# Mixture of experts: first two tiles' rows by one-hot products of 512 columns, last two tiles placed by one-hot products

## The edit

`TAIL = 2`: the last two tiles of a layer are kept in `Ytail`, 128 rows, copied by VectorE (first) and ScalarE (second), and one product of 128 rows for each bank places both; only the tiles before them are scattered. The sums of the loaded rows are turned into a bank before that product, where they came after it. The rows of the first tile are picked with the one-hot matrix as the weights and 512 columns of the rows moving, copied to `X0` and turned; those of the second tile are picked likewise into `X`, in place of a gather. TensorE multiplies 512 constant columns by the identity twice into a bank that nobody reads at that time. The turning of the last modulation moves behind the first pick.

```diff
+TAIL = 2
 # PE, before the tiles
-                turn_modulation(BATCHES.index(LATE_MODS[layer]))
                 freed(pe, "rt", layer)
+                for _ in range(2):
+                    mm(psum[UP_BANK][:, :], ident, con[:, 0:HALF], start=True, stop=True)
                 freed(pe, "cum", layer)
...
-                pe.wait_ge(picked, layer + 1)
-                for k in range(KD):
-                    a, m = k // 4, k % 4
+                def pick_rows(ps, n):
+                    pe.wait_ge(picked, 2 * layer + n + 1)
                     for i in range(NT):
-                        ins = mm(psum[ROWS_BANK][:, P * m + CAP * a : P * m + CAP * a + CAP], h_rows[:, a, i, P * m : P * m + P],
-                                 mo["pick"][:, i, :], start=i == 0, stop=i == NT - 1)
+                        for a in range(2):
+                            ins = mm(ps[CAP * a : CAP * a + CAP, :], mo["pick"][:, i, :], h_rows[:, a, i, :], start=i == 0, stop=i == NT - 1)
+                    ins.then_inc(sems["rows_picked"], 1)
+                pick_rows(psum[ROWS_BANK], 0)
+                turn_modulation(BATCHES.index(LATE_MODS[layer]))
+                pe.wait_ge(first_rows, 2 * layer + 1)
+                for m in range(4):
+                    ins = nc.tensor.transpose(psum[ROWS_BANK][:, P * m : P * m + P], mo["X0"][:, P * m : P * m + P], ident)
                 ins.then_inc(sems["rows_full"], 2)
...
                 ins.then_inc(full_of("slots", layer), 1)
-                freed(pe, "slots", layer)
-                freed(pe, "adt", BATCHES.index(LATE_MODS[layer]))
+                pick_rows(psum[PICK_BANK], 1)
 # PE, after the tiles
-                place_tile(0)
-                place_tile(1)
-                for k in range(KD):
-                    if k + 2 < KD:
-                        place_tile(k + 2)
+                def add_chosen(k):
+                    ps = open_bank("yt", layer, k)
                     for i in range(NT):
                         pe.wait_ge(summed, NT * layer + i + 1)
-                        ins = mm(bank("yt", layer, k)[:, P * i : P * i + P], chosen_rows[1][:, i, P * k : P * k + P], ident, start=False, stop=i == NT - 1)
-                    ins.then_inc(full_of("yt", layer, k), 1)
+                        mm(ps[:, P * i : P * i + P], chosen_rows[1][:, i, P * k : P * k + P], ident, start=i == 0, stop=False)
+                add_chosen(0)
+                add_chosen(1)
+                pe.wait_ge(sems["y_ready"], end + 1)
+                for k in range(KD):
+                    mm(bank("yt", layer, k)[:, 0:T], mo["Ytail"][:, P * k : P * k + P], mo["scat"],
+                       start=False, stop=True).then_inc(full_of("yt", layer, k), 1)
+                    if k + 2 < KD:
+                        add_chosen(k + 2)
 # DVE, routing: the second tile's one-hot matrix
+                    V.tensor_tensor(second[n], mo["in_slot"][:, rows, 0:CAP], hit[:, :, 1:2].to_broadcast([P, NT, CAP]), ALU.mult)
...
+                dve.wait_ge(loops[layer]["rows_picked"], 1)
+                V.tensor_tensor(mo["pick"], second[0], second[1], ALU.add).then_inc(picked, 1)
 # ACT, before and after the tiles
+                act.wait_ge(sems["rows_picked"], 1)
+                nc.scalar.activation(mo["X0"], psum[ROWS_BANK][:, :], ACT.Copy).then_inc(first_rows, 1)
+                act.wait_ge(sems["rows_picked"], 2)
+                nc.scalar.activation(mo["X"], psum[PICK_BANK][:, :], ACT.Copy).then_inc(first_rows, 1)
...
+                scale_rows(0)
+                turned_rows(end + 2)
+                scale_rows(1)
+                scale_rows(2)
+                act.wait_ge(sems["down_full"], end + 2)
+                for side in range(2):
+                    ins = nc.scalar.activation(mo["Ytail"][CAP : P, HALF * side : HALF * side + HALF],
+                                               psum[DOWN_BANK][CAP * side : CAP * side + CAP, :], ACT.Copy)
+                ins.then_inc(sems["y_ready"], 1)
 # POOL: no gather for the second tile; one more behind the last scatter
-                gather(idx[:, 1:2])
...
+                pool.wait_ge(sems["hS_ready"], tiles)
+                gather(idx[:, COLS - 1 : COLS])
                 pool.wait_ge(sems["rows_stored"], all_stored)
```

More of the change, by code:

```diff
@@ L224 @@
     ("mid0", P), ("inc0", P), ("mid1", P), ("inc1", P), ("last0", P), ("last1", P),
-    ("fold", FOLD), ("upto", P), ("slot_ids", P), ("to_less", 2 * NT), ("token_less", NT), ("before", NE * (NE + 1)), ("piece", 1),
+    ("fold", FOLD), ("upto", P), ("iota128", P), ("to_less", 2 * NT), ("token_less", NT), ("before", NE * (NE + 1)), ("piece", 1),
     ("cosc", 2 * 64), ("sinc", 2 * 64), ("cosd", 2 * 32), ("sind", 2 * 32),
@@ L247, in take @@
         self.at[name] = (bank, self.used[bank])
-GATE_BANK, UP_BANK, ROWS_BANK, DOWN_BANK, HIDT_BANK, SPARE_BANK = 0, 1, 2, 4, 6, 7
-YT_BANKS = (SPARE_BANK, 3, 5, ROWS_BANK, GATE_BANK, UP_BANK, HIDT_BANK, DOWN_BANK)
+GATE_BANK, UP_BANK, ROWS_BANK, PICK_BANK, DOWN_BANK, TURN_BANK, HIDT_BANK, SPARE_BANK = 0, 1, 2, 3, 4, 5, 6, 7
+YT_BANKS = (SPARE_BANK, PICK_BANK, TURN_BANK, ROWS_BANK, GATE_BANK, UP_BANK, HIDT_BANK, DOWN_BANK)
 SCAN_GROUPS = {"decays": ("b01", "b23", "kT", "rl"), "products": ("sc", "U0", "U1", "U2", "U3"), "outputs": ("o",)}
@@ L307, in plan_banks @@
         banks.take("cum", layer, bank=HIDT_BANK)
-        banks.take("adt", BATCHES.index(LATE_MODS[layer]), bank=DOWN_BANK)
+        banks.take("adt", BATCHES.index(LATE_MODS[layer]), bank=TURN_BANK)
         banks.take("slots", layer, bank=SPARE_BANK)
@@ L389, in trunk_kernel @@
                      ("place", (2, NT * NE)), ("pp", (NE + 1, NE)), ("hit", (NT, COLS)),
-                     ("in_tile", (2 * NT, 2 * COLS)), ("put1", (NT, P))], c_flat, KD * T)
-        mo["pick"] = mo["put1"][:, :, 0:CAP]
-        mo |= carve([("X", (HALF,)), ("in_slot_end", (2 * NT * P - HALF,)), ("hS", (KD // 2, P)), ("Y", (HALF,))], c_flat, KD * T)
+                     ("in_tile", (2 * NT, 2 * COLS)), ("pick", (NT, CAP)), ("X0", (HALF,))], c_flat, KD * T)
+        mo["put1"] = mo["X0"][:, 0 : NT * P].rearrange("p (i n) -> p i n", i=NT)
+        mo |= carve([("X", (HALF,)), ("in_slot_end", (2 * NT * P - HALF,)), ("hS", (KD // 2, P)), ("Y", (HALF,)), ("Ytail", (D,))], c_flat, KD * T)
         mo |= carve([("sg", (WIDE,)), ("hid", (WIDE,)), ("hidT", (NF // 2, P))], h_flat, KD * T)
@@ L423, in trunk_kernel @@
         cleared, weighed, scaled_rows, summed = sem("cleared"), sem("weighed"), sem("scaled_rows"), sem("summed")
-        picked = sem("picked")
+        picked, first_rows = sem("picked"), sem("first_rows")
         route_max, route_exp, assigned, slots_known, table_ready, idx_ready = (
             sem("route_max"), sem("route_exp"), sem("assigned"), sem("slots_known"), sem("table_ready"), sem("idx_ready"))
-        loop_names = ("gate_half", "up_half", "down_half", "idx_copied", "to_copied", "gathered", "rows_full", "hS_ready", "gate_full", "up_full", "sg_ready", "hid_ready", "hidT_full",
+        loop_names = ("gate_half", "up_half", "down_half", "idx_copied", "to_copied", "gathered", "rows_full", "rows_picked", "hS_ready", "gate_full", "up_full", "sg_ready", "hid_ready", "hidT_full",
                       "hidT_ready", "down_full", "y_ready", "rows_stored", "back0", "back1", "back2")
@@ L678, in set_up @@
                 nc.gpsimd.memset(mo["prime"][:, 0:1], 0.0).then_inc(sems["y_ready"], 1)
+                pool.dma_start(mo["prime"][0:1, 1:2], consts_d[0:1, 0:1]).then_inc(sems["gathered"], 16)
             def experts(layer):
@@ L697, in experts @@
                 pool.wait_ge(sems["rows_stored"], 16 * NT)
-                gather(idx[:, 1:2])
                 pool.wait_ge(rows_clear, 16 * DEPTH * 2 * NT)
-                last = first_tile(pool, NE + 1)
+                last, tiles = first_tile(pool, NE + 1), first_tile(pool, NE)
                 all_stored = pool.value_load(mo["firsti"][0:1, NE + 2 :].bitcast(mybir.dt.int32), min_val=16, max_val=16 * (TILES + NT))
@@ L717, in experts @@
                                             oob_is_err=False).then_inc(sems["rows_stored"], 16)
+                pool.wait_ge(idx_ready, layer + 1)
+                pool.wait_ge(sems["hS_ready"], tiles)
+                gather(idx[:, COLS - 1 : COLS])
                 pool.wait_ge(idx_ready, layer + 1)
@@ L875, in experts, with gate, turned_rows @@
                 act.wait_ge(sems["rows_stored"], 16 * NT)
-                with act.Fori(0, first_tile(act, NE)) as tile:
-                    g = tile + 1
-                    act.wait_ge(sems["gate_full"], g)
+                def gate(tile):
+                    act.wait_ge(sems["gate_full"], tile)
                     nc.scalar.activation(mo["sg"], psum[GATE_BANK][:, 0:WIDE], ACT.Silu).then_inc(sems["sg_ready"], 1)
-                    act.wait_ge(sems["hidT_full"], g)
+                def turned_rows(tile):
+                    act.wait_ge(sems["hidT_full"], tile)
@@ L883, in experts, with scale_rows @@
```

(67 more changed lines are left out.)

## The program it belongs to

```python
# per layer l
lat = lat + m_lat[2] * o_lat                     # the mixer's output, gated
lat = lat + m_lat[5] * hier_moe(modulate(rms_norm(lat, norm2_g[l]), m_lat[3], m_lat[4]), *mp)

def hier_moe(h, ...):
    idx, wts = ...                               # top group, then its top-2 experts
    a = jnp.einsum('td,edf->tef', t, w_gate)
    u = jnp.einsum('td,edf->tef', t, w_up)
    hid = jax.nn.silu(a) * u * gates[..., None]  # gates: 0 but for the two chosen experts
    y = jnp.einsum('tef,efd->td', hid, w_down)
```

## Baseline

| what | before |
|---|---|
| median of 3 runs | 1165.9 us (1163.53 to 1168.39) |
| profiled execution: its own time | 1167.84 us |
| profiled execution: its span | 1166.0 us |
| TensorE (PE) busy | 1092.2 us, 94% |
| VectorE (DVE) busy | 394.2 us, 34% |
| ScalarE (ACT) busy | 227.0 us, 19% |
| GpSimd (POOL) busy | 134.9 us, 12% |
| chain of waits: share of PE | 80% |
| chain, layer 0: last scattered tile's products end | 623.28 us |
| chain, layer 0: its scatter (`y_rows<-cT`) | 625.27 to 631.80 us |
| chain, layer 0: rows back (`arena<-y_rows`) | 632.91 to 638.50 us |
| chain, layer 0: first product of the end (L1946) | 641.84 us |
| chain, layer 1: the same product | 1145.15 us |

### Its profile

How to read it: one execution, slowest core, us unless ns; L and a number is a source line. 1 busy time by engine, 2 the same in 40 slices (tenths; PEclk the granted TensorE clock), 3 DMA queues, 4 the chain that set the end, 5 groups by cost and what they waited for, 6 DMA issues and landing times.

```text
span 1166.0 us, 15909 instructions
## 1 busy us (share of the span) xinstructions
PE 1092.2 (94%) x6030; PEld 605.8 (52%) x6030; DVE 394.2 (34%) x962; ACT 227.0 (19%) x533; POOL 134.9 (12%) x226
## 2 busy tenths in 40 slices
PE   5999999999999999999997899999999999999997
PEld 1355545446456754555543544456657555555544
DVE  5323243443654511111111464554735211111113
ACT  2311200433124100000001232334543000000010
POOL 0000201010100112221122100000000122212220
PEclk9999999999999799999999589999998899999997
DMA  9843837361838969999999513222059999999972
GB/s 368 337 189 144 324 117 298 144 228 71 349 166 337 421 250 417 417 418 417 418 419 372 228 51 130 79 84 73 1 214 420 418 416 417 417 418 417 418 300 100
DMA packets 47119, 327.14 MB, mean 281 GB/s; under 512 B 7656, under 2 KB 9064, under 8 KB 16848
## 3 DMA queue, kind: packets, MB, share of 16 engines
q1 hardware_dynamic: 36000, 296.05, 62.3%
q0 software_dynamic: 11056, 30.21, 6.9%
HBM read 312.02 MB, written 21.76 MB: 286 GB/s over the span
## 4 chain that ended last, share of the span: by engine, by line
PE 80%; DMA 8%; DVE 4%; ACT 3%; SPq 3%; issue 1%; POOL 0%; DVEq 0%; POOLq 0%; ACTq 0%
PE bank L1918 19%; PE bank L1841 14%; PE bank L1934 10%; PE bank L1833 9%; PE bank L2130 7%; DMA ring<-in_proj 3%; DMA arena<-in_moe 2%; PE bank L1868 2%; PE bank L1955 2%; PE bank L1946 2%; PE bank L1751 2%; PE bank L1876 2%; SPq L634 2%; DMA arena<-y_rows 1%; PE bank L2052 1%
## 5 line engine op out<-in xcount | busy, mean ns | idle before, releaser
L1918 PE MATMUL bank<-arena,cT 128*64 128x256 f32 x1664 | 188.5, 385 | 2.2 <-DVE arena L1443 1.6
L1841 PE MATMUL bank<-ring,hT 128*128 128x512 f32 x384 | 170.7, 600 | 4.3 <-ACT hT L812 3.0
L1918 PEld LDWEIGHTS bank<-arena,cT 128*64 128x64 f32 x1664 | 122.0, 139 | 74.3 <-issue 18.5
L1841 PEld LDWEIGHTS bank<-ring,hT 128*128 128x128 f32 x384 | 72.6, 193 | 91.5 <-issue 88.3
L1934 PE MATMUL bank<-arena,hT 128*64 128x512 f32 x416 | 95.4, 599 | 12.6 <-ACT hT L883 12.3
L1833 PE MATMUL bank<-hT,ring 128*128 128x384 f32 x320 | 104.8, 488 | 0.0
L1494 DVE TENSOR_TENSOR hT<-bank,hT 128x256 f32<-128x256 f32 x38 | 16.1, 425 | 235.3 <-PE bank L1918 235.3
L2130 PE MATMUL bank<-cT,ring 128*128 128x384 f32 x256 | 85.3, 490 | 0.7 <-DMA ring<-in_proj 0.7
L1918 PE MATMUL bank<-ring,cT 128*64 128x256 f32 x768 | 85.0, 379 | 0.0
L1833 PEld LDWEIGHTS bank<-hT,ring 128*128 128x128 f32 x320 | 60.6, 190 | 44.6 <-issue 4.1
L1499 DVE COPY cT<-bank 128x512 f32<-128x512 f32 x38 | 26.3, 692 | 140.6 <-PE bank L1934 140.6
(11 more groups left out here) (310 smaller groups left out, 1154.5 us busy)
## 6 DMA issues: line engine op xcount, KB each, us to landing
arena<-in_moe SPq DMA_DIRECT2D x132, 1024.0 KB, 25.3
ring<-in_proj SPq DMA_DIRECT2D x41, 2048.0 KB, 10.6
ring<-in_moe SPq DMA_DIRECT2D x60, 1024.0 KB, 28.4
y_rows<-cT POOLq DMA_DIRECT2D x12, 512.0 KB, 8.0
arena<-y_rows POOLq DMA_DIRECT2D x12, 512.0 KB, 6.5
h_rows<-hT POOLq DMA_DIRECT2D x6, 512.0 KB, 12.1
arena<-in_hyconst SPq DMA_DIRECT2D x1, 1792.0 KB, 11.8
xT<-in_x SPq DMA_DIRECT2D x1, 1536.0 KB, 8.1
```

Source lines behind the costliest of these rows:

```text
L1841: ins = mm(ps[:, :], src[:, k, P * i : P * i + P], w[:, k, :], start=k == 0, stop=k == KD - 1)
L1918: ins = mm(psum[kind][CAP * side : CAP * side + CAP, 0:WIDE], rows, w[:, k, WIDE * side : WIDE * side + WIDE], start=k == 0, stop=k == KD - 1)
```

## A guess before measuring

The prediction took TensorE, at a halved clock, to bound the kernel where the change acts. Savings of 4 + 14 + 11 = 29 us, shaded to 26, gave 1140 us, between 1122 and 1157.

## On the chip

Change in run time: -2.4%.

The changed kernel took 1139.3 us (median of 4 runs, 1135.75 to 1141.22) where the kernel before, on the same chip, took 1167.1 us (the three executions of the table before and a fourth): 27.8 us less, a ratio of 0.9762 with a 95% interval of 0.9726 to 0.9799. The profiled execution after has a span of 1136.2 us.

What follows compares the result with a forecast made beforehand.

Steps and rivals of the forecast that it cites:

- The ends gain because the idle stretch ahead of them goes and the clock stays up: Layer ends: clock stays up without idle stretch; layer 1's 18 us become about 10, layer 0's 25 about 12.
- Eight idle microseconds ahead of the placing in layer 1: End of layer 1: the last tile ends near 1137 and the placing starts at 1145, after eight idle microseconds.
- The last scatter comes one tile earlier, so the sums are ready in time and only the copy of the last tile is waited for: End of layer 1: last scatter 12 us earlier, only the last tile's copy, about 2 us, waited for; 6 saved.
- Contention delays layer 0's last tile by 2.5 us, and the next layer's first projections lose 4 us to the clock: End of layer 0: rows beside last weights cost about 2.5 us; clock drop may cost first projections some 4 us.
- The start saves 2 us per layer, if the constant products hold the clock up: Start of the experts: first tile some 4.5 us earlier if clock holds; weighed at 2 us per layer, 4 in all.
- The sum of 29, shaded to 26 us: Whole kernel: start 4, end of layer 1 14, end of layer 0 11; sum 29, shaded to 26, giving 1140 us.

## Afterwards

### Why the number was right and its main reason only in part

The main cause of the 27.8 us is that the products at the end of each layer run at full clock, where they ran at half. In layer 0 the placing (the eight one-hot products with the turning of the sums) took 23.3 us at clock 0.50 (1.2 GHz) and takes 10.3 us at 1.00 (2.4 GHz). With dummy products that kept TensorE busy through the waits of the kernel before, and no wait made shorter, the clock stayed up there, that placing took 13.9 us, and the kernel 14.8 us less. So some 9.4 of the 13 us are the clock, and some 3.5 the form of the products: at full clock a bank takes 1.32 us with placing products of 128 rows (two tiles at once) and 1.70 with 64.

The clock falls in the changed kernel too. Two things are shown to bring it back, or up, for the placing:

- In the profiled execution it fell earlier, in the last tile (0.57 from 632 to 636, 0.59 from 1117 to 1121), behind the waits for weights and ScalarE, and was back while that tile's down products ran. The placing found it at 1.00.
- The form. With placing products of 128 rows (64 of them zero) in the kernel before, and nothing else changed, the same wait and the same fall (at 641) were followed by a rise (by 648, early in the placing), and the kernel took 1148.1 us instead of 1167.0: 18.9 us less, of which some 6 are the shorter banks themselves (16 banks by 0.38 us, an estimate). In the changed kernel without its constant products the clock fell right ahead of layer 0's placing and was back within it. With 64 rows, in the kernel before, it stayed at 0.50 though TensorE was busy for 18 of 18 us; and with 64 rows put back into a variant of the changed kernel whose clock falls right ahead of the placing, the end of layer 0 stayed at 0.50 and took 46.7 us instead of 35.0.

Not shown is how the 27.8 us divide between these two: the changed kernel as it stands was not run with 64-row placing, and the same 64-row products did not pull down a clock that was up.

The Trainium skill, on its page "TensorE: Matmul & The Clock Gate", Part 1, says that the gate is set by how busy the engine has been recently. The trace agrees for the fall, which comes in the idle wait; for the rise it does not, as long as busy means the records' share, which was 18.00 of 18 us at 0.50. That share hides lost time: at 0.50 a bank took 3.15 us with 64 rows and 2.56 with 128, for the same columns. Whether the lost time or the rows keep the clock down is open.

Point by point:

- *The ends gain because the idle stretch ahead of them goes and the clock stays up* (8 us in layer 1, most of 11 in layer 0). This is the step that failed in its mechanism. The idle time did not go: TensorE still waits 1.8 + 2.3 + 2.0 us in the last tile and behind it in layer 0, and the clock still falls. It is back before the placing begins, and so the placing runs at full clock as forecast, by another way. The size was about right: the ends became 10.8 and 11.2 us shorter, where 11 and 14 were forecast. That another way gave nearly the forecast size is in part luck.
- *Eight idle microseconds ahead of the placing in layer 1.* This reading was wrong: TensorE was busy for 3.29 of the 8 us, with three placing products among them, and idle for 1.91 and 2.92 us at a time. The clock fell behind these shorter waits.
- *The last scatter comes one tile earlier, so the sums are ready in time and only the copy of the last tile is waited for* (6 us in layer 1). Half right. The rows are fetched earlier but share the DMA engines with the last weights: a load takes 14.9 us (median) instead of 6.6 in layer 0 and 9.6 instead of 6.5 in layer 1, and the rows still end the last wait. Freeing the last tile from ScalarE's queue left the time at 1137.8 us. Beyond what 128-row placing gave in the kernel before, the ends gained only 1.1 us in layer 0 and 3.0 in layer 1.
- *Contention delays layer 0's last tile by 2.5 us, and the next layer's first projections lose 4 us to the clock.* The first was too small: the last tile took 18.0 us against 13.4, by the weights, ScalarE's order and the lowered clock. The second is no new cost: the first 48 records of the projections took 23.56 us, 2.7 more than the 20.85 of a run whose clock was up there, but the kernel before paid nearly the same (23.13).
- *The start saves 2 us per layer, if the constant products hold the clock up.* Short in the size, and the condition held only in part: the tiles' stretch became 4.4 and 3.3 us shorter. With the constant products the clock still fell in the second pick of layer 0; without them it fell as the first pick began and was back within it, and the kernel took 1136.8 us, no more. Behind the old pick of 64-column products it stayed at 0.50 for 17 us (about 393 to 410). With the whole start put back the kernel took 1143.7 us; the difference of 3 to 4 us lies within the spread of that run (1138.06 to 1148.71).
- *The sum of 29, shaded to 26 us*, came to 27.8: the ends gave 22.0 us by the profiles where 25 were forecast, the starts 7.7 where 4 were.

Open: whether the rise in the new pick has the same cause as that in the placing. The run with the old pick changed the second tile's gather and the order around it too, and the old pick alone was not tried. The old pick's products use all 128 rows, so the number of rows can't be the whole answer.

### What to carry to other kernels

Where a stage runs at half clock behind a wait, look at the clock beyond the wait: if it stays down while the engine is busy, try the products that follow in another form, here over 128 rows with zeros in half of them, before working on the wait. Three zero-padded products of 128 rows in a row cost 4.21 us at half clock where three of 64 rows cost 4.20; but where they alternate with other products of 128 rows the 64-row form cost 1.70 us for each bank instead of 1.32 at full clock, and the padding gave back 18.9 us in all. And work that is fetched earlier may land in a stretch where the DMA engines are full; read their share there first.

### What the runs showed of the hardware

- A fallen clock stayed at 0.50 through 18 us in which TensorE was busy all the time with 64-row products of 384 columns and transposes of 128 columns; the same sequence with 128 rows was at 1.00 again early in it (fall at 641, full clock by 648). Rows and tightness of the sequence changed together.
- The same 64-row sequence did not pull down a clock that was up: with the wait filled it ran at 1.00 for 13 us in both layers, and so it did where the wait was 0.53 us.
- For the same columns at the same clock, 64-row products between 128-row ones cost more than 128-row products: 3.15 against 2.56 us for each bank at 0.50, 1.70 against 1.32 at 1.00.
- Two dummy products of 512 columns did keep the clock from falling at the first pick (0.50 from 390 to 393 without them); in layer 0 it then fell in the second pick, and the time of the whole did not change.
